# Two-layer decoder trunk on 8 cores: lin and gate of mixer C projected by halves of their channels, with small products in TensorE's gaps

### What is the reference?

```python
def mixer_cd(h, w_in, conv_c_w, conv_c_b, c_ln_g, c_ln_b, conv_d_w, w_out):
    proj = h @ w_in
    c = proj[..., :C_WIDTH] * jax.nn.sigmoid(proj[..., C_WIDTH:2 * C_WIDTH])
    c = causal_depthwise_conv(c, conv_c_w) + conv_c_b.astype(c.dtype)
    c = jax.nn.silu(layer_norm(c, c_ln_g, c_ln_b))
    gate_b, gate_c, hv = jnp.split(proj[..., 2 * C_WIDTH:], 3, axis=-1)
    d = gate_b * causal_depthwise_conv(gate_c * hv, conv_d_w)
    return jnp.concatenate([c, d], axis=-1) @ w_out
```

### Which lines change?

The warm-up grows from 21 to 57 products. `busy(n)` adds n products of 64 x 64 on ident into columns 64 to 127 of the bank STAT, which nothing reads: 2 ahead of the first average, 6 behind turn(TR_GB), none ahead of turn_y. lin and gate are no longer made by `columns_of` but by `lin_and_gate`: own products of the first halves (part 0, the channels of blocks 0 and 2), then both halos (cd_first), then part 1 of lin (cd_done 1) and of gate (cd_done 2), with 128 columns a group in place of 256. `turn_c(0)` stands in the middle of gate's part 1, `turn_c(1)` between the halves of gc, with one turn more in all. The sigmoid, the product, the turn and the copy are made for part 0 with the halo and again for part 1; cT_ready goes to 2. VectorE does the second product behind own_products(0), GpSimd waits for cT_ready 2 ahead of its third product. The banks are 0 and 2 (lin), 1 and 3 (gate), 6 (gc), 0 (hv), 1 (gb).

```diff
-WARM_UP = 21
+WARM_UP = 57
+BUSY_Y, BUSY_C, BUSY_V = 0, 2, 6
-LAST_OF = {S_GATE: C_CD + 8, S_MID: C_CD + 4, S_TAPS: C_CD + 4}
+LAST_OF = {S_GATE: C_CD + 8, S_MID: C_CD, S_TAPS: C_CD}
...
+        LIN, GATE, GC, HV, GB = (0, 2), (1, 3), 6, 0, 1
...
             pool.wait_ge(cT_ready, 1)
             for n, (i, e) in enumerate(POOL_TAPS):
+                if n == 2:
+                    pool.wait_ge(cT_ready, 2)
...
+            act.wait_ge(cd_first, 1)
+            act.wait_ge(norm_ready, 2)
+            act.activation(sil[:, 0, 0:P], ps[:, GATE[0], 0:P], ACT.Sigmoid, scale=rstd[:, R_CD:R_CD + 1])
+            act.activation(sil[:, 0, 2 * P:3 * P], ps[:, GATE[0], 2 * P:3 * P], ACT.Sigmoid,
+                           scale=rstd[:, R_CD + 1:R_CD + 2]).then_inc(cd_act, 1)
...
+            own_channels(0)
+            act.activation(cT[:, :, 0:HALO], ps[:, tr_bank(TR_C), P:2 * P].rearrange("p (j i) -> p j i", j=4), ACT.Copy)\
+                .then_inc(cT_ready, 1)
             act.wait_ge(cd_done, 2)
-            act.wait_ge(norm_ready, 2)
-            scaled(sil[:, 0, :], 1, ACT.Sigmoid)
-            copy_channels(TR_C, cT[:], cT_ready)
+            act.activation(sil[:, 0, P:2 * P], ps[:, GATE[1], 0:P], ACT.Sigmoid, scale=rstd[:, R_CD:R_CD + 1])\
+                .then_inc(cd_act, 1)
+            own_channels(1).then_inc(cT_ready, 1)
...
+            def busy(count):
+
+                for _ in range(count):
+                    pe.matmul(ps[0:OWN, STAT, OWN:2 * OWN], ident[:, 0:OWN], ident[:, 0:OWN], start=True, stop=True)
...
+            def lin_and_gate():
+
+                for k in range(KD):
+                    if k % 4 == 0:
+                        pe.wait_ge(*raw_ready(C_CD + k // 4))
+                    pe.wait_ge(xT_ready, 4 + k // 4)
+                    half_own(C_CD, LIN[0], 0, k)
+                    if k == 1:
+                        turn_x(TR_X2, 1, 1)
+                for k in range(KD):
+                    if k % 4 == 0:
+                        pe.wait_ge(*raw_ready(C_CD + 2 + k // 4))
+                    half_own(C_CD + 2, GATE[0], 0, k)
+                    if k == KD // 2:
+                        row_totals(1)
+                pe.wait_ge(xT_ready, 6)
+                all_halo(C_CD, LIN[0])
+                all_halo(C_CD + 2, GATE[0]).then_inc(cd_first, 1)
+                for k in range(KD):
+                    ins = half_own(C_CD, LIN[1], 1, k)
+                    if k == 3:
+                        ins.then_inc(chunk_done, 1)
+                ins.then_inc(cd_done, 1)
+                for k in range(KD):
+                    ins = half_own(C_CD + 2, GATE[1], 1, k)
+                    if k == 3:
+                        ins.then_inc(chunk_done, 1)
+                        turn_c(0)
+                ins.then_inc(cd_done, 1)
...
-            for i in range(5):
-                columns_of([C_CD + 2 * i, C_CD + 2 * i + 1], W, (i % 4, i % 4), 2 * P, False, True, 1 if i == 0 else None,
-                           between={2: turn_c, 4: turn_y}.get(i), with_halo=i < 4).then_inc(cd_done, 1)
+            lin_and_gate()
+            for i, bank in ((2, GC), (3, HV), (4, GB)):
+                columns_of([C_CD + 2 * i, C_CD + 2 * i + 1], W, (bank, bank), 2 * P, False, True, None,
+                           between={2: lambda: turn_c(1), 4: turn_y}.get(i), with_halo=i < 4).then_inc(cd_done, 1)
...
+            busy(BUSY_C)
             pe.wait_ge(conv_done, 1)
             average(c_acc, 2).then_inc(mean_done, 1)
             turn(TR_GB, sil[:, 0, 0:2 * P], P, (gb_ready, 1))
 
+            busy(BUSY_V)
             pe.wait_ge(csq_ready, 1)
...
             v.wait_ge(cT_ready, 1)
             own_products(0, OWN)
+            v.wait_ge(cd_act, 2)
+            product(h[:, 0, P:2 * P], ps[:, LIN[1], 0:P], R_CD, sil[:, 0, P:2 * P]).then_inc(c_ready, 1)
             pool_sums(0)
             own_sums(0, OWN)
             pool_sums(1)
+            v.wait_ge(cT_ready, 2)
             own_products(1, OWN // 2)
```

More of the change, by code:

```diff
@@ L375, in build @@
                              "cn_ready", "c_out", "d_out"))
+        cd_first = sem("cd_first")
         cdo_done, x3_ready, pair_done, x3T_ready, h1T_ready, y_done = (
@@ L482, in build @@
         TR_C = TR_X2 + 2
-        TR_Y, TR_GB, TR_X3 = TR_C + 1, TR_C + 2, TR_C + 3
+        TR_Y, TR_GB, TR_X3 = TR_C + 2, TR_C + 3, TR_C + 4
         TR_H1 = TR_X3 + 2
@@ L910, in bank_free @@
                     pe.wait_ge(xT_ready, 3 + (2, 3)[o - TR_X2])
-                elif o == TR_C:
-                    pe.wait_ge(cT_ready, 1)
+                elif o in (TR_C, TR_C + 1):
+                    pe.wait_ge(cT_ready, o - TR_C + 1)
                 elif o == TR_Y:
@@ L1263, in both_halves, with turn_c, half_own @@
                 return ins
-            def turn_c():
-                turn(TR_C, h[:, 0, 0:3 * P], P, (c_ready, 1))
+            def turn_c(n):
+                pe.wait_ge(c_ready, n + 1)
+                bank_free(TR_C + n)
+                pieces = ((0, 0), (2 * P, P)) if n == 0 else ((P, 0),)
+                for src, dst in pieces:
+                    ins = pe.transpose(ps[:, tr_bank(TR_C + n), dst:dst + P], h[:, 0, src:src + P], ident[:])
+                ins.then_inc(tr_done, 1)
+            def half_own(c0, bank, part, k, last=False):
+                at = k % 4 * W + part * P
+                for e in range(2):
+                    ins = pe.matmul(ps[OWN * e:OWN * e + OWN, bank, 0:P], x_turned[:, k, HALO:Q],
+                                    some_columns(c0 + k // 4, at + 2 * P * e, P), start=k == 0, stop=k == KD - 1,
+                                    skip_group_check=True)
+                return ins
@@ new lines, in all_halo @@
+            def all_halo(c0, bank):
+                for k in range(KD):
+                    ins = halo(bank, 2 * P, x_turned[:, k, :], [some_columns(c0 + k // 4, k % 4 * W + P * j, P)
+                                                                for j in range(4)], P, False, k == KD - 1)
+                return ins
+            def lin_and_gate():
[20 more added lines that the diff above has]
+                ins.then_inc(cd_done, 1)
+                for k in range(KD):
+                    ins = half_own(C_CD + 2, GATE[1], 1, k)
[3 more added lines that the diff above has]
+                ins.then_inc(cd_done, 1)
@@ L1556, in _ @@
             v.wait_ge(cd_act, 1)
-            products(0, 0, c_ready)
+            product(h[:, 0, 0:P], ps[:, LIN[0], 0:P], R_CD, sil[:, 0, 0:P])
+            product(h[:, 0, 2 * P:3 * P], ps[:, LIN[0], 2 * P:3 * P], R_CD + 1, sil[:, 0, 2 * P:3 * P]).then_inc(c_ready, 1)
             def own_products(i, n):
@@ L1577, in _ @@
             pool_sums(1)
+            v.wait_ge(cT_ready, 2)
             own_products(1, OWN // 2)
             pool_sums(2)
-            v.wait_ge(cd_act, 2)
+            v.wait_ge(cd_act, 3)
             v.wait_ge(cd_done, 4)
-            products(1, 3, y_ready)
+            products(1, HV, y_ready)
             own_sums(1, OWN // 2)
```

11 lines of the change are left out of this document (8 added, 3 removed).

### What did one profiled run look like?

The page is one execution under the profiler, slowest core; times in us unless marked ns, Lnnn a source line. Parts: engine busy times, 40 slices in busy tenths (PEclk is TensorE's granted clock), DMA queues, the critical chain, the costliest instruction groups (busy, mean ns, idle before and its releaser), DMA issues.

```text
span 406.8 us, 6788 instructions; the slowest of 8 cores (402.8 to 406.8 us)
## 1 busy us (share of the span) xinstructions
PE 392.3 (96%) x2874; PEld 255.1 (63%) x2874; DVE 153.8 (38%) x337; ACT 116.1 (29%) x179; POOL 69.1 (17%) x89
## 2 busy tenths in 40 slices
PE   4999999999999999999999999999999879999995
PEld 4998689986799899846534334543367555333431
DVE  1777486777896881112121101000032762100000
ACT  3684742358622541164302010000012022010100
POOL 1003004462063663000000000000002950000000
PEclk9898999999999999999999999999999979999999
DMA  7999999739982255699598999999999999999991
GB/s 134 277 335 341 349 341 345 274 106 297 331 298 106 104 185 183 214 267 324 180 302 273 315 337 338 352 342 345 344 342 319 329 346 337 342 347 346 346 337 73
DMA packets 20094, 115.96 MB, mean 285 GB/s; under 512 B 2592, under 2 KB 3584, under 8 KB 8416
## 3 DMA queue, kind: packets, MB, share of 16 engines
q1 hardware_dynamic: 19776, 115.13, 85.3%
q10 hardware_dynamic: 288, 0.39, 0.4%
HBM read 115.25 MB, written 0.26 MB: 284 GB/s over the span
## 4 chain that ended last, share of the span: by engine, by line
PE 84%; DVE 6%; POOL 5%; DMA 2%; ACT 1%; issue 1%; SPq 0%; DVEq 0%; POOLq 0%; ACTq 0%
PE ps L1048 19%; PE ps L1261 16%; PE ps L872 10%; PE ps L874 9%; PE ps L873 9%; PE ps L1055 9%; PE ps L888 4%; POOL taps_pool L657 2%; DMA ring<-w_all 2%; POOL rot L630 1%; PE ps L989 1%; PE ps L993 1%; PE ps L1002 1%; DVE w_parts L1394 1%; DVE c_acc L1570 1%
## 5 line engine op out<-in xcount | busy, mean ns | idle before, releaser
L872 PE MATMUL ps<-w_parts,xg 128*128 128x512 f32 (+1 forms) x204 | 83.7, 410 | 0.0
L874 PE MATMUL ps<-w_parts,xg 128*128 128x512 f32 (+1 forms) x204 | 81.4, 399 | 0.0
L873 PE MATMUL ps<-w_parts,xg 128*128 128x512 f32 (+1 forms) x204 | 81.2, 398 | 0.0
L1394 DVE TENSOR_TENSOR w_parts<-ring,w_parts 128x1024 fp32r<-128x1024 f32 x40 | 50.7, 1287 | 17.2 <-ACT w_parts L677 16.4
L874 PEld LDWEIGHTS ps<-w_parts,xg 128*128 128x128 f32 (+1 forms) x204 | 52.2, 256 | 5.0
L873 PEld LDWEIGHTS ps<-w_parts,xg 128*128 128x128 f32 (+1 forms) x204 | 52.5, 257 | 4.6 <-issue 0.2
L872 PEld LDWEIGHTS ps<-w_parts,xg 128*128 128x128 f32 (+1 forms) x204 | 52.2, 256 | 4.8 <-issue 0.2
L677 ACT ACTIVATE w_parts<-ring 128x1024 fp32r<-128x1024 f32 x40 | 42.1, 1059 | 26.7 <-PE ps L874 26.5
L657 POOL TENSOR_TENSOR taps_pool<-cT,vecs 128x992 f32<-128x992 f32 x5 | 13.5, 2730 | 156.3 <-ACT cT L827 155.9
L1537 DVE SCALAR_TENSOR_TENSOR h<-ps,rstd,sil 128x256 f32<-128x256 f32 (+4 forms) x10 | 4.7, 513 | 56.4 <-PE ps L1048 49.8
L1048 PE MATMUL ps<-ring,x_turned 128*64 128x512 f32 (+2 forms) x120 | 22.9, 520 | 0.0
(11 more groups left out here) (230 smaller groups left out, 525.8 us busy)
## 6 DMA issues: line engine op xcount, KB each, us to landing
ring<-w_all SPq DMA_DIRECT2D x54, 1024.0 KB, 18.4
w_raw<-w_all SPq DMA_DIRECT2D x16, 1024.0 KB, 19.3
xg_raw<-w_all SPq DMA_DIRECT2D x12, 1024.0 KB, 19.3
ring<-w_all SPq DMA_DIRECT2D x10, 768.0 KB, 20.5
extra<-w_all SPq DMA_DIRECT2D x5, 1024.0 KB, 20.7
extra<-w_all SPq DMA_DIRECT2D x3, 768.0 KB, 6.5
xT<-xT_d SPq DMA_DIRECT2D x8, 256.0 KB, 9.1
ring<-w_all SPq DMA_DIRECT2D x8, 256.0 KB, 9.7
```

The source lines that it names most:

```text
L872: pe.matmul(o, x_hi, hi, start=first, stop=False)
L873: pe.matmul(o, x_lo, hi, start=False, stop=False)
L874: return pe.matmul(o, x_hi, lo, start=False, stop=last)
L1394: v.tensor_tensor(part_of(1, u), raw_unit(u), part_of(0, u).bitcast(F32), ALU.subtract)\
```

### How long did it take before?

| | us |
|---|---|
| median of 3 runs | 408.02 |
| lowest, highest | 407.81, 408.03 |
| profiled execution, its own time | 408.59 |
| its span, core 0 (the slowest) | 406.8 |
| spans of cores 1 to 7 | 404.8, 404.8, 404.7, 404.7, 402.8, 403.3, 403.1 |
| busy: TensorE, VectorE, ScalarE, GpSimd (core 0) | 392.3, 153.8, 116.1, 69.1 |

### What was predicted before the run?

TensorE and the weight stream, 1.6 us behind it, were taken to bound the kernel. The start's 1.45 plus 1.55 of TensorE's later 5.0 gave 3.0 us, from the median 408.02 to 405.0; range 402.9 to 407.5.

### What happened to the run time?

The kernel now needs 0.65% less time.

The changed kernel takes **405.64 us** (median of 4 runs, 405.57 to 405.86), against 408.02 in the runs shown of before; the ratio, measured on one chip, is 0.9935 with a 95% interval of 0.9920 to 0.9951. The forecast was 405.0 with a range of 402.9 to 407.5. In many executions of the experiments the cores of one die or both had a lower granted clock (0.81 in parts): those executions are left out of every ratio, and where an experiment has no others, only its undisturbed cores are read.

The account below looks back on a forecast made before the run.

Parts of the forecast that it names:

- (a): Start of TensorE: the warm-up of 57 products holds the full clock until data come at about 10 us; gain 1.45 us.
- R2: Rival: the start gives nothing on the slowest core as its clock falls again; only 1.55 us remain, 406.5; 18%.
- R3: Rival: the low clock at 37 to 40 us is gone from every late core, 1.7 us more, 403.3; 12%.
- (b): lin and gate by halves: pairs of 128 columns cost 0.11 us, total stays 7.0; bound 1.8 us more if weight loads decide.
- The taps begin 3.1 us earlier: Mixer C on GpSimd: the halves make cT_ready 1 come at 310.0 us instead of 313.1.
- The average starts 2.1 us earlier: TensorE's first average: gains 2.1 us, not 3.1, because VectorE waits 0.9 us for cd_done 4, behind hv.
- (c): Waits behind the halves: TensorE waits 0.6 us for c_ready 2, VectorE 0.9 for hv; the average comes 2.1 us earlier.
- (d): Small products at the averages: cost 0.1 us at full clock; a kept clock saves 0.85 on the second average, 2.2 behind.
- (e): The rest: unchanged load buffers, later release of chunks 61 to 64, and a GpSimd wait for cT_ready 2, all taken as covered.
- the sum: TensorE alone gains 5.0 us by its first product on x3T; with the stream's limit, 1.45 + 1.55 = 3.0 us off core 0.
- the cap: Kernel's end: the stream of weights stands only 1.6 us behind TensorE, so it lets 1.55 us of the later gain through.
- R1: Rival: the stream of weights is no wall, so all of 5.0 + 1.45 us counts, 401.6; 8%.

Follow-up runs that it names:

- the kernel with the wide warm-up: The changed kernel with a warm-up of 21 products of 192 columns in place of 57 of 64; ratio to the kernel before 0.9956 (0.9938 to 0.9974).
- the two kernels with short loads: Five of the last six chunks loaded by half: in the changed kernel 403.92 us, one run; in the kernel before ratio 1.0010 (0.9997 to 1.0024).
- the 28 pads: The changed kernel with 28 more products of no use (112 records) behind row_norms; no time or ratio given.

### Why the prediction came out, and where a step failed

**(a) The warm-up: right for the late core, 0.26 too large.** 1.45 forecast, 1.19 measured from slowest to slowest core, 13.07 for the second k where 12.9 was named. The low stretch at 35 to 39 stayed on five cores, the middle case between R2 and R3. It costs those cores some 1.7 us, and the three slowest, 1, 5 and 7, are among them. Core 0 was to stay the slowest; it ended at 401.4, and core 1 was last. The warm-up alone moved the mean span by 0.2 us only.

**(b) The halves' cost: right.** On core 5 of the kernel with the wide warm-up, where nothing stops them, 32 + 16 records take from 304.85 to 307.62, 0.115 a pair; 0.11 was forecast if columns decide.

**"The taps begin 3.1 us earlier": failed in size on the slowest core**, 1.2 measured. The taps were to begin 12.2 us behind lin's start and began after 13.0 to 14.6. What it left out is the stop. Without one, core 5 of the wide warm-up has its taps at 12.26.

**"The average starts 2.1 us earlier" failed**: it starts 0.8 later, counted from lin. This is (c), and the step that was wrong in sign on the slowest core. Against the working, on core 1: turn_c(0) at 13.1 us behind lin for 11.05, of which 1.8 goes with the stop (core 5 of the wide warm-up has 11.3); the wait for c_ready 2 at 0.30 (0.6 forecast); gc's second half and hv 9.97 us from turn_c(1) to cd_done 4, with 9.25 forecast; so VectorE waits 1.54 (0.9 forecast); and the bias, taken at 0.5, takes 0.97. Where there is no stop (core 5 of the wide warm-up) the average is still only 1.3 us earlier than before (29.7), because of the last terms. The mechanism was named; of its terms the wait for c_ready 2 was too large and the others too small, and the stop wasn't in the sum at all. The trace of before has none at that place, with 5.8 us for the 256 records that take 4.5 here.

**(d) The small products: right.** Clock 1.00 from there to TensorE's last product on all cores, second average 1.10, 2.8 us per core where they work.

**(e) and the sum: the cap held, what stood above it did not.** 5.0 us were to reach the first x3T product, 1.9 did. The stream was to let 1.55 through at the end; it did let 0.66 (1.92 - 1.26), since the last landing moved from 399.81 to 399.44 only: later, in relation to lin's start, by 0.8. That is within what cores differ by: the last landing comes 100.5 to 102.4 us behind lin's start in before, 100.7 to 102.8 in the change, and the forecast took core 0's for the core that would end last. TensorE's end lies 1.2 behind the landing (1.1 forecast). R1, a stream that is no wall, is out by the two kernels with short loads: by one run, 408.02 - 403.92 = 4.1 us is what the change would bring without it, start included. The Trainium skill's figure of about 358 GB/s for a core of a streaming pair (DMA: Bandwidth & Descriptors, Where 436 GB/s comes from) isn't reached here: 331 in 218:400, 353 in the best full slice.

That the predicted span, 403.8, came out to the tenth is luck: 1.2 us of the difference are the slower final store of core 0 in the one execution shown of before. Without that store the two profiled executions differ by 1.85 us, with 3.0 forecast: 0.26 is missing in (a) and 0.89 in what came through at the end. By the medians 2.4 us were gained. The failed step (c) cost the total little: on core 5 of the wide warm-up the average and x3T came 2.6 us earlier than on core 5 of the change, and the end didn't.

### What carries over to other kernels?

Where the loads stand 1 to 2 us behind the engine, ask first what the last landing does: here most of what was gained upstream beyond the change (the stop avoided, the clock at 35) was given back in waits for the last chunks, and a kernel with fewer bytes at the end showed it. Narrower products need more instructions in the same time, and an edit that lengthens the stream shifts everything behind it, so read idle time with the releaser "issue" on the new trace before judging a reordering by its own terms. And a step that starts 3 us earlier is worth what its last wait allows: here VectorE still had to wait for hv.

### What did the runs show of the hardware?

**The stop of 0.15 to 2.3 us.** It stood at records 4540, 4796 or 5052 of TensorE, 256 apart, in all eight kernels with halves, and moved to other products or out of sight when products were added or taken away far ahead of it. The 256 records ahead of these places run in 4.5 us in the changed kernel (a stop on every core), in 5.1 to 5.4 with the wide warm-up (six of the eight cores stop) and with the 28 pads (two of eight), and in 5.8 in the kernel before (none). So the halo products of lin and gate back to back, followed by the narrow ones, are the halves' own part in it: they need their instructions sooner. The pace alone doesn't decide, as stops also stand at 5052 behind 6.7 to 7.6 us. In the changed kernel a packet of 16 KB on the instruction queue falls into the window of the stop:

```profile
q1 hardware_dynamic: 177, 1.30, 97.6%
q8 instruction: 1, 0.02, 2.4%
```

(core 1, 304:308, packets, MB, share). The kernel before has such a packet in the same window and no stop. What differs is when it lands. The trace has 24 of these packets for the 6175 records of the changed kernel, about one for 256, and on its eight cores the packet ends 1.0 to 1.5 us ahead of the product behind the stop; in before it ends 2.2 to 3.1 us ahead of records 4540 and 4796. On core 3 the packet starts 2.5 us behind record 4540 and the stop is 0.47 us, on core 2 it starts 4.2 us behind and the stop is 1.97. That the packet is the next block of 256 instructions, and that TensorE stops when it lands late, fits all profiles: no such stop has its packet more than 1.6 us ahead, though some packets land as late and no stop shows. What holds the packet up, full DMA queues or something else, is not shown: no run emptied the queues there.

**VectorE's bias beside GpSimd.** 0.43 us before, 0.97 after, for the same 128 x 256 numbers. Before, VectorE's bias and GpSimd's sum beside it (core 0):

```profile
328.38 0.43 DVE L1587 TENSOR_TENSOR c_acc<-c_acc,vecs 128x256 f32<-128x256 f32 x1
```

```profile
328.48 0.91 POOL L667 TENSOR_TENSOR d_acc<-d_acc,d_tap 128x256 f32<-128x256 f32 x1
```

GpSimd in 327:330 of core 1 after, with the bias from 327.44 to 328.41:

```profile
326.70 0.62 POOL L668 TENSOR_TENSOR d_tap<-yT,vecs 128x256 f32<-128x256 f32 x1
327.40 0.72 POOL L672 TENSOR_TENSOR d_acc<-d_acc,d_tap 128x256 f32<-128x256 f32 x1
```

The bias begins 0.04 behind a GpSimd sum and ends 0.3 behind that sum's end. The Trainium skill (SBUF — State Buffer, Who interferes with whom) has it that a VectorE instruction with two SBUF inputs and a GpSimd instruction that reads SBUF exclude each other for a whole instruction, and the first to start goes on. The rows agree: after, the sum began first, and the bias lasts for the 0.68 us that are left of it and 0.29 more; before, the bias began first, and the sum took 0.91 us for 0.72. The first tap product of GpSimd in the earlier trace rows fits too: 4.15 us beside VectorE's 2.22, where its second takes 2.18. GpSimd's products for mixer D begin 1.43 us ahead of the bias now and 1.30 before: 0.13 us earlier turned the order, and made the end of mixer C 0.5 us later.

**Sums of one column.** Eight products of 64 columns in the place of eight of one cost 0.05 us more in all on most cores (2.63 for 2.58), and with them the 3.4 us at 1.2 GHz that followed were gone on all eight cores of the kernel with halves (seven had them with one column) and on seven of eight without; there core 6 still has them from 35.2. What else lets the clock fall there stays open.
